# Eight-core encoder trunk: the next head's triangular factors formed amid the merging, own room for the lanes, head outputs through DRAM, and weight low parts on VectorE

### Which function is being tuned?

```python
def gated_deltanet_mixer(h, w_in, conv_w, A_log, dt_bias, out_norm_w, w_out):
    proj = h @ w_in                                       # B_IN_WIDTH = 4 * 1024 + 32
    qkv = jax.nn.silu(centred_conv(proj[..., :3 * DN_WIDTH], conv_w))     # 5 taps
    ...
    q = l2_normalize(...) * (DN_HEAD_DIM ** -0.5)
    k = l2_normalize(...)
    o_fwd = chunk_gated_delta(q, k, v, beta[:, :, 0], g[:, :, 0])
    o_bwd = chunk_gated_delta(q[:, ::-1], ..., g[:, ::-1, 1])[:, ::-1]
    o = o_fwd + o_bwd
    o = o * lax.rsqrt(jnp.mean(o * o, axis=-1, keepdims=True) + EPS) * out_norm_w
    o = o.reshape(B, S, DN_WIDTH) * jax.nn.silu(z)
    return o @ w_out

def chunk_gated_delta(q, k, v, beta, g):
    ...
    A = jnp.where(strict, jnp.einsum('bhncd,bhnsd->bhncs', kb, kc) * decay, 0.0)
    sol = lax.linalg.triangular_solve(A, rhs, left_side=True, lower=True, unit_diagonal=True)
    ...
    def step(state, xs):
        v_new = u_i - jnp.einsum('bhcd,bhde->bhce', w_i, state)
        out = jnp.einsum('bhcd,bhde->bhce', qd_i, state) + jnp.einsum('bhcs,bhse->bhce', qk_i, v_new)
        state = state * jnp.exp(gl_i)[..., None, None] + jnp.einsum('bhcd,bhce->bhde', kd_i, v_new)
        return state, out

def trunk(x, ...):                  # layer 0: dilated attention (not touched), layer 1: the above
    for i in range(DEPTH):
        h = rms_norm(x, norm_w[i])
        ...
```

### What was edited?

`make_low(h + 1)` and `token_factors(h + 1)` stand after the second rows' first two groups, ahead of the last rows; the keys are turned and multiplied earlier for it. `lanes` and `ltmp` get their own room in SBUF instead of lying over `xm`. Finished heads no longer stay in SBUF: the output goes to a ring of two, from there to DRAM, and the first six come back at once, over `decay`, in the last head. `finish(h)` and `gate_outputs(h)` follow the recurrence of their own head, amid the first convolution of head h + 2. VectorE forms the low parts of the heads' weight tiles from head 0's merging on: one amid the merging, two in steps 4 and 7 of the recurrence, one after the outputs.

```diff
+SPILLED = DH - 2
+SPLIT_STEPS = ((4, 2), (7, 3))
 ...
-        heads_by_slot = take(DH, OWN)
 ...
         o_dir = take(DIRS, IN_CH, P)
+        lanes = take(BLK, BLK)
+        ltmp = take(BLK * BLK // 4)
+        head_ring = take(2, OWN)
 ...
-        used[0] = inv_t0 + NU * P
-        lanes = take(BLK, BLK)
-        ltmp = take(BLK * BLK // 4)
+        heads_again = decay.rearrange("p u t -> p (u t)")[:, 0:SPILLED * OWN]...
 ...
 # TensorE
             def turn_keys(h, half):
 ...
-                if half == 0 and h > 1:
-                    pe.wait_ge(gated, h - 1 + HEAD_FREE)
             def turn_outputs(h):
-                pe.wait_ge(proj_evicted[0], B0 + 3 * (min(h + 2, DH - 1) + 1) + EV_FREE)
                 pe.wait_ge(oscaled, h + 1)
                 for c in range(OWN_CH):
-                    mm = pe.transpose(psum[0 if h + 1 < DH else 5][:, c * P:(c + 1) * P], ...
+                    mm = pe.transpose(o_bank[:, c * P:(c + 1) * P], o_own[:, c, :], ident[:, :])
                 def carry(g):
 ...
                     if h and g == 1:
-                        pe.wait_ge(osq_step, (h - 1) * O_STEPS + 1)
+                        pe.wait_ge(gated, h + HEAD_FREE)
 ...
-                    if h and g == 1:
-                        turn_outputs(h - 1)
-                if more:
-                    turn_keys(h + 1, 0)
-                second_rows(0)
-                if more:
-                    turn_keys(h + 1, 1)
-                second_rows(1)
+                    if more and g == 1:
+                        for half in range(2):
+                            turn_keys(h + 1, half)
+                for half in range(2):
+                    second_rows(half)
+                    if more:
+                        key_products(h + 1, half)
                 for g in range(UNIT_GROUPS):
                     last_rows(g)
                     if g + 2 < UNIT_GROUPS:
                         second_rows(g + 2)
-                    if more and g == 1:
-                        for half in range(2):
-                            key_products(h + 1, half)
 ...
                 if more:
                     end_of_front(h + 1, more > 1)
-                else:
-                    turn_outputs(h)
+                turn_outputs(h)
 # VectorE
+            def split(w, b):
+                dve.wait_ge(w_hi_done, w + (1 + W_FREE))
+                dve.wait_ge(w_lo_done, w + W_FREE)
+                dve.tensor_tensor(w_lo[:, b, :], w_raw[:, b, :], w_hi[:, b, :].bitcast(F32),
+                                  ALU.subtract).then_inc(w_lo_done, 1)
             def make_low(h, half):
 ...
+                if h:
+                    dve.wait_ge(carry_made, h * UNIT_GROUPS)
 ...
                 for g in range(UNIT_GROUPS):
                     add_rows(g, first_made, 4, first_out)
-                    if g == 0:
-                        if h:
-                            finish(h - 1)
-                        if h and more:
-                            convolve(h + 1, 1)
-                    if g == 1 and h:
-                        gate_outputs(h - 1)
+                    if g == 0 and h and more:
+                        convolve(h + 1, 1)
                 for g in range(2):
                     add_rows(g, second_made, 6, second_out)
+                if h and more:
+                    split(B0 + 4 * (h + 2) + 1, 1)
                 if more:
+                    token_factors(h + 1)
+                    for half in range(2):
+                        make_low(h + 1, half)
                     convolve(h + 1, 2, 0, 2)
 ...
-                    elif more and g == 1:
-                        token_factors(h + 1)
-                if more:
-                    for half in range(2):
-                        make_low(h + 1, half)
                 def background(i, part):
 ...
+                    if more > 1:
+                        for step, which in SPLIT_STEPS:
+                            if (step, 0) == (i, part):
+                                split(B0 + 4 * (h + 2) + which, which % 2)
 ...
                     rest_of_front(h + 1)
+                finish(h)
                 if more > 1:
-                    convolve(h + 2, 0)
-                if not more:
-                    finish(h)
-                    gate_outputs(h)
+                    convolve(h + 2, 0, 0, 2)
+                gate_outputs(h)
+                if more > 1:
+                    split(B0 + 4 * (h + 3), 0)
+                    convolve(h + 2, 0, 2, 3)
 # ScalarE
                 token_roots(h)
+                if h:
+                    output_rms(h - 1)
 ...
                 if more:
                     split(B0 + 4 * (h + 2) + 1, 1)
+                    take_raw(3, 1, h + 1)
 ...
-                    if g == 1 and h:
-                        output_rms(h - 1)
                     if g == 1 and more:
                         silu(h + 1, 0)
                 if more:
-                    take_raw(3, 1, h + 1)
-                    take_keys(h + 1, 0)
                     silu(h + 1, 1)
                     square_q(h + 1)
-                if more:
-                    take_keys(h + 1, 1)
+                    for half in range(2):
+                        take_keys(h + 1, half)
                     decays(h + 1, 0, NU if h == 0 else IN_UNITS)
 # GpSimd, in front(h, fill), three times
-                if fill:
+                if fill and h == 0:
                     split(...)
 # SyncE
+                if h > 1:
+                    sp.wait_ge(gated, h - 1 + HEAD_FREE)
+                    sp.dma_start(head_rows[:, h - 2, :], head_ring[:, h % 2, :]).then_inc(heads_spilled, 16)
 ...
+                sp.wait_ge(heads_spilled, SPILLED * 16)
+                sp.wait_ge(qkt_back, DH)
+                sp.wait_ge(qkm_done, DH)
+                sp.dma_start(heads_again, head_rows).then_inc(heads_back, 16)
```

More of the change, by code:

```diff
@@ L201, in program @@
         x1_rows = nc.dram_tensor("x1_rows", (P, KD, OWN), F32, kind="Internal").ap()
+        head_rows = nc.dram_tensor("head_rows", (P, SPILLED, OWN), F32, kind="Internal").ap()
         blocks = nc.dram_tensor("blocks", (NB, NU, BLK, BLK), F32, kind="Internal").ap()
@@ L271, in program @@
         heads0 = used[0]
-        heads_by_slot = take(DH, OWN)
-        assert used[0] <= ARENA
-        def head_out(h):
-            return heads_by_slot[:, (h + 1) % DH, :]
         gates_by_channel = sq[0:4 * DH, 0, :]
@@ L318, in program @@
         o_dir = take(DIRS, IN_CH, P)
-        assert used[0] <= heads0 + OWN
+        lanes = take(BLK, BLK)
+        ltmp = take(BLK * BLK // 4)
+        head_ring = take(2, OWN)
+        assert used[0] <= ARENA
         o_own = rhs
@@ L322, in program, with head_out @@
         qkm = take(IN_CH, P)
-        used[0] = inv_t0 + NU * P
-        lanes = take(BLK, BLK)
-        ltmp = take(BLK * BLK // 4)
-        assert used[0] <= b_end
+        heads_again = decay.rearrange("p u t -> p (u t)")[:, 0:SPILLED * OWN].rearrange("p (h t) -> p h t", t=OWN)
+        def head_out(h):
+            return heads_again[:, h, :] if h < SPILLED else head_ring[:, h % 2, :]
         used[0] = gt0
@@ L468, in program @@
         gated = sem("gated")
+        heads_spilled = sem("heads_spilled")
+        heads_back = sem("heads_back")
         own_step = sem("own_step")
@@ L854, in turn_outputs @@
             def turn_outputs(h):
-                pe.wait_ge(proj_evicted[0], B0 + 3 * (min(h + 2, DH - 1) + 1) + EV_FREE)
                 pe.wait_ge(oscaled, h + 1)
                 for c in range(OWN_CH):
-                    mm = pe.transpose(psum[0 if h + 1 < DH else 5][:, c * P:(c + 1) * P], o_own[:, c, :], ident[:, :])
+                    mm = pe.transpose(o_bank[:, c * P:(c + 1) * P], o_own[:, c, :], ident[:, :])
                 mm.then_inc(oh_turned, 1)
@@ L1607, in gate_outputs @@
                 dve.wait_ge(oh_turned, h + 1)
-                dve.scalar_tensor_tensor(out=head_out(h), in0=psum[0 if h + 1 < DH else 5][:, 0:OWN],
+                if h > 1:
+                    dve.wait_ge(heads_spilled, (h - 1) * 16)
+                dve.scalar_tensor_tensor(out=head_ring[:, h % 2, :], in0=o_bank[:, 0:OWN],
                                          scalar=onorm[:, 0:1], in1=z_silu[:, h % 2, :], op0=ALU.mult,
@@ L1986, in split_head @@
                 act.wait_ge(gated, k + (1 + HEAD_FREE))
+                if k < SPILLED:
+                    act.wait_ge(heads_back, 16)
                 act.activation(h_hi[:, k, 0:OWN], head_out(k), ACT.Copy).then_inc(h_hi_done, 1)
@@ L2162, in layer_b @@
                                        ALU.subtract).then_inc(h_lo_pool, 1)
+                pool.wait_ge(w_lo_done, B0 + B_TILES + 2 + W_FREE)
                 for i in range(2, O_TILES):
```

### Where does the old version spend its time?

How to read it: one execution, slowest core, us unless ns; L and a number is a source line. 1 busy time by engine, 2 the same in 40 slices (tenths; PEclk the granted TensorE clock), 3 DMA queues, 4 the chain that set the end, 5 groups by cost and what they waited for, 6 DMA issues and landing times. The chain is left out here.

```text
span 1506.9 us, 19117 instructions; the slowest of 8 cores (1493.4 to 1506.9 us)
## 1 busy us (share of the span) xinstructions
PE 1290.5 (86%) x7127; PEld 1106.5 (73%) x7127; DVE 875.5 (58%) x1692; ACT 595.4 (40%) x1397; POOL 331.8 (22%) x196
## 2 busy tenths in 40 slices
PE   3999999999999999985887688787969787886776
PEld 1788888888888888874756577676867777776655
DVE  5432355225522552245676868788787879697733
ACT  4344333443343334341335354435352534353412
POOL 1311112111211121103433222222221313122103
PEclk9999999999999999996989889898989898897779
DMA  7402201221021201114113121212121212121002
GB/s 206 80 29 71 57 29 42 58 56 44 29 56 52 61 32 39 33 48 142 56 42 87 48 60 43 56 34 52 28 67 32 67 24 62 32 56 37 11 28 84
DMA packets 75139, 81.77 MB, mean 54 GB/s; under 512 B 30848, under 2 KB 59656, under 8 KB 74792
## 3 DMA queue, kind: packets, MB, share of 16 engines
q1 hardware_dynamic: 75048, 80.55, 20.5%
HBM read 70.31 MB, written 10.22 MB: 53 GB/s over the span
## 5 line engine op out<-in xcount | busy, mean ns | idle before, releaser
L2072 POOL TENSOR_TENSOR w_lo<-w_raw,w_hi 128x1024 fp32r<-128x1024 f32 (+1 forms) x88 | 211.1, 2400 | 804.6 <-ACT w_hi L1713 804.6
L555 PE MATMUL bank<-h_hi,w_hi 128*128 128x512 f32 x672 | 275.6, 410 | 5.5 <-POOL w_lo L2072 5.5
L555 PE MATMUL bank<-h_hi,w_lo 128*128 128x512 f32 x672 | 265.4, 395 | 0.0
L555 PE MATMUL bank<-h_lo,w_hi 128*128 128x512 f32 x672 | 264.3, 393 | 0.0
L1167 DVE SCALAR_TENSOR_TENSOR arena<-bank,arena 128x384 f32<-128x384 f32 (+2 forms) x96 | 51.6, 538 | 250.7 <-PE bank L626 250.5
L555 PEld LDWEIGHTS bank<-h_hi,w_hi 128*128 128x128 f32 x672 | 128.0, 190 | 29.4 <-issue 6.2
L555 PEld LDWEIGHTS bank<-h_hi,w_lo 128*128 128x128 f32 x672 | 127.3, 189 | 28.1
L555 PEld LDWEIGHTS bank<-h_lo,w_hi 128*128 128x128 f32 x672 | 127.9, 190 | 22.8
L1392 DVE SCALAR_TENSOR_TENSOR arena<-arena,conv_w 128x1024 f32<-128x1024 f32 (+1 forms) x96 | 128.3, 1337 | 2.9
L1467 DVE TENSOR_TENSOR arena<-arena 48x30 f32<-48x30 f32 (+14 forms) x240 | 120.1, 500 | 9.4 <-DMA arena<-blocks 2.6
L1713 ACT ACTIVATE w_hi<-w_raw 128x1024 fp32r<-128x1024 f32 (+1 forms) x88 | 89.5, 1021 | 74.5 <-PE bank L555 43.4
(11 more groups left out here) (238 smaller groups left out, 2440.7 us busy)
## 6 DMA issues: line engine op xcount, KB each, us to landing
w_raw<-d_wA SPq DMA_DIRECT2D x40, 512.0 KB, 3.9
w_raw<-d_wB SPq DMA_DIRECT2D x40, 512.0 KB, 3.8
arena<-d_xT SPq DMA_DIRECT2D x16, 512.0 KB, 8.9
arena<-gate_rows SPq DMA_DIRECT2D x24, 256.0 KB, 6.4
arena<-xch SPq DMA_DIRECT2D x8, 528.0 KB, 4.7
xch<-arena SPq DMA_DIRECT2D x4, 528.0 KB, 5.9
xch<-arena SPq DMA_DIRECT2D x8, 264.0 KB, 4.8
arena<-bias_copies SPq DMA_DIRECT2D x16, 128.0 KB, 6.7
```

The costliest lines, as they stand in the source:

```text
L555: mm = pe.matmul(ps_proj[n][:, :], wt, ht, start=(r == 0), stop=(r == per - 1))
L2072: pool.tensor_tensor(w_lo[:, b, 0:n], w_raw[:, b, 0:n], w_hi[:, b, 0:n].bitcast(F32), ALU.subtract).then_inc(w_lo_done, 1)
```

### What were the times without the change?

| | before |
|---|---|
| time, lowest and highest of the two runs | 1507.94 and 1623.82 us |
| time of the profiled execution | 1508.78 us |
| its span (slowest core), and spans of all cores | 1506.9 us, 1493.4 to 1506.9 us |
| PE / DVE / ACT / POOL busy, share of the span | 86% / 58% / 40% / 22% |
| chain that ended last, by engine | PE 20%, DVE 19%, DMA 3%, issue 3%, ACT 2% |
| mean granted TensorE clock | 0.917 to 0.923 |
| one head in the middle (from one `make_low` to the next, 967.31 to 1048.89 us) | 81.6 us |

### What happened to the run time?

The kernel needs nearly the same time, 0.36% less.

The changed kernel takes 1502.46 us (median of 10 runs) beside 1507.11 us before (median of 9) on the same chip; the ratio is 0.9964, with a 95% interval of 0.9953 to 0.9975, so 5.4 us are gained (gains and losses are given here as the difference of two ratios times 1507 us). One run of each kernel was of the slower kind in which the cores of a die show a lower clock, and the ratio leaves those out. Forecast were 1496 us, a gain of 12 us.

The account below looks back on a forecast made before the run. VectorE was taken to set the pace between recurrences, with TensorE nearly full in the recurrence. Gains of 2.0 to 2.6 us a head, six heads in full, less friction, made 12 us of 1508: 1496 us, range 1472 to 1518.

Parts of the forecast that it names:

- 2.0 to 2.6 us a head in six heads: Sum of the gains between recurrences, in the recurrence and from the moved factors; less some friction, 12 us of 1508.
- GpSimd's splits make VectorE stand still, and without them 1.1 us net a head are gained between the recurrences: Between recurrences: stalls of about 2.0 and 1.5 us go, two VectorE splits of 1.2 us come; about 1.1 us gained.
- 1 us a head gained in the recurrence: Recurrence: two stalls of over 2 us become two 1.2 us operations; may free 2 us of VectorE, 1 us counted.
- the early factors gain 0.5 us a head: Factors (3.19 us) leave the place before the first fill, which waited 1.10 us, but delay the recurrence; 0.5 us gained.
- The path I named as the strongest to the other side: Factors (3.19 us) plus a 1.5 us wait delay every recurrence, savings hidden; 4.5 us in seven heads, 1540 us; slower by over 2%: 0.05.
- spill and return of the heads cost nothing on the path: Head loop: spilling the heads and bringing them back was counted as costing nothing on the path.

Follow-up runs that it names:

- the kernel with the narrow splits: The kernel before, with GpSimd's low parts for the heads' weight tiles formed in 8 of 1024 columns only and no split on VectorE; ratio 0.9731.

### Why was the prediction wrong?

The kernel came out 5.4 us faster (0.9964) where 12 us were forecast. That is the difference of two effects, and both were mis-sized: moving the splits (the forming of the weights' low parts) from GpSimd to VectorE gains 26 us when made alone (0.9825), and the new order takes 21 us of that back. The main cause of the small gain is where two things stand in the order: the next head's factors ahead of the merging's last rows, and ScalarE's eviction of the gate projection ahead of the merging's copies. With both put back and everything else of the change kept, the ratio is 0.9823, like that of the move of the low parts alone, 0.9825. With the factors alone put back it is 0.9870, so they are the larger part.

The forecast counted 2.0 to 2.6 us a head in six heads. Heads 1 to 5 did gain 2.1 us each, but that was luck: the move of the splits gave 4.6 us a head where 2.1 were counted, and the new order cost 2.5 where it was to gain 0.5. The count of heads failed too: only those five have the gain. Head 0 became 3.3 us longer, as its merging grew from 21.1 to 27.1 us, and head 6 0.3 us longer; with the factors put back head 0's merging took 21.0 us.

- **Step: GpSimd's splits make VectorE stand still, and without them 1.1 us net a head are gained between the recurrences.** The mechanism was right: the large convolution steps went from 7.23 to 5.20 us for four. The term was too small. For four small steps I expected 4 us without the split, as GpSimd's additions of the masks would still hold them; they took 2.05 us. In the kernel with the low parts alone moved, VectorE is further along and the masks fall on two other operations, which lose about 1.2 us together (0.82 and 1.18 us where 0.43 and 0.35 are usual). With the low parts alone moved, the merging shortened by 2.0 us.
- **Step: 1 us a head gained in the recurrence.** Too small as well: 2.5 us. I counted the stall of the split and left out what waited behind it on GpSimd. Before, the decayed keys of both directions (2.78 us) followed the last split (2.38 us) at once, and held VectorE's substitution until just before the outputs:

```profile
1007.37 0.34 DVE L1544 SCALAR_TENSOR_TENSOR arena<-bank,arena 128x128 f32<-128x128 f32 x1
1007.63 2.24 DVE L1467 TENSOR_TENSOR arena<-arena 48x130 f32<-48x130 f32 x1
1009.90 0.80 DVE L1471 TENSOR_TENSOR arena<-arena 48x130 f32<-48x130 f32 x1
1010.74 1.85 DVE L1467 TENSOR_TENSOR arena<-arena 48x108 f32<-48x108 f32 x1
1012.62 0.27 DVE L1471 TENSOR_TENSOR arena<-arena 48x108 f32<-48x108 f32 x1
```

  These are rows of VectorE's timeline of the kernel before; operations of 48x130 and 48x108 take 0.28 and 0.26 us (medians) where GpSimd is quiet. With no splits in its queue GpSimd forms the forward keys 28 us before the first sum of the outputs, where it was 5 us (means of 40 heads, with the low parts alone moved and before), so outside this end.
- **Step: the early factors gain 0.5 us a head.** This failed in its sign, and is the larger part of what was given back. I weighed a fill's wait of 1.10 us against a later start of the recurrence and counted 0.5 us gained. In fact VectorE's 3.19 us of factors, its wait of 0.7 us for ScalarE's decays, and ScalarE's key norms between two products of TensorE all came onto the path that ends the merging: TensorE stood 6.18 us within its last rows (6.1 us in the mean of 40 heads, 0.0 before), and saved 1.3 us of wait behind them. With the factors put back behind them the merging was 2.9 us shorter, the recurrence 1.2 us longer, and the ratio 0.9870 instead of 0.9964. The path I named as the strongest to the other side (every recurrence delayed by the factors and their wait) was this one, but I gave it 4.5 us in each of seven heads. By the kernel with the factors put back it costs 1.4 us in each of heads 1 to 5 and 4.1 us in head 0, 14 us in all.
- **Step left out: the eviction of the gate projection.** The sum put the pieces moved on ScalarE at nothing and gave no reason. Standing first, the eviction waits for the gated outputs and has its table load of 1.28 us in front of the copies, and the merging's first copies wait behind it (2.01 us of TensorE). Put back alone it brings 0.9938; put back together with the factors 0.9823 instead of 0.9870. The intervals of each pair overlap, so its size is loose; the heads' periods (0.4 and 2.1 us shorter) point the same way.
- **Step: spill and return of the heads cost nothing on the path.** Right as far as the intervals tell (4 to 6 us to either side): with all of it kept and only the two placements undone, the ratio was 0.9823 (0.9783 to 0.9862), and without it 0.9825.

Which operations suffer tells how GpSimd's work costs VectorE time. In the heads of the kernel before and of the changed order with GpSimd's splits, taken over all cores, convolution steps of 128x1024 have a median of 1.28 us alone and 2.00 us (up to 3.51) beside a GpSimd operation on two inputs, and the substitution's operations of 48x234 take 0.40 us alone and 2.48 beside it. Operations of VectorE that take an input from a PSUM bank keep their time, 0.34 against 0.34 us for 128x128 and 0.68 against 0.69 for 128x512, and beside GpSimd's memset the convolution's median stays at 1.27. One kind with a single large input loses too: the convolution's first operation of 128x256 (TENSOR_SCALAR) takes 0.35 us alone and 1.19 us (median, up to 2.44) beside such an operation. The Trainium skill, "SBUF — State Buffer", section "Who interferes with whom", says that VectorE and GpSimd share one pair of SBUF ports, that this pair is an exclusive lock, and that a VectorE operation with two SBUF inputs meets only a GpSimd operation that reads SBUF. The trace agrees with that in the steps and the substitution (two SBUF inputs), the operations with a PSUM input and the memset. The Trainium skill, "GPSIMD Engine Reference", section "Engine selection", puts GpSimd at about half of VectorE's speed for elementwise work on two inputs; the trace agrees, with 2.38 us against 1.22 us for the same split.

TensorE's granted clock moved too, and what it adds isn't settled. Two heads of the kernel with the low parts alone moved, core 3, merging and recurrence of each (the columns: stretch, its us, busy us with instructions of TensorE's products, its weight loads, VectorE, ScalarE and GpSimd, granted clock, DMA share, GB/s):

```profile
1016.79:1039.51 22.72, 16.33 (x135) 15.15 (x135) 20.26 (x34) 14.19 (x41) 2.13 (x2) 1.00 0.25 62
1039.51:1084.29 44.78, 42.17 (x229) 35.65 (x230) 33.65 (x98) 15.43 (x35) 6.79 (x8) 0.92 0.13 37
1091.22:1116.92 25.70, 19.15 (x134) 17.97 (x134) 21.00 (x34) 14.58 (x41) 2.33 (x2) 0.87 0.27 60
1116.92:1162.22 45.30, 42.08 (x229) 35.47 (x230) 33.04 (x98) 15.38 (x35) 6.79 (x8) 0.92 0.13 35
```

The merging took 22.7 us at a granted clock of 1.00 in one head and 25.7 us at 0.87 in the next. Averaged over 40 heads, TensorE was at its lower level (1.2 GHz) for 7.9 us of each merging before, 4.6 us with the low parts moved, and 7.2 us in the changed kernel. Part of what a shorter wait brings may therefore come by way of the clock, and part of the losses too; whether the clock falls because of the waits or lengthens them was not separated.

### What carries over to other kernels?

Where VectorE sets the pace, count the time of GpSimd's two-input operations as lost to VectorE's operations on SBUF inputs, and follow GpSimd's queue behind the one that is moved: here GpSimd's splits cost 40 us of 1507 and cost 14 us on VectorE. Before a piece is moved ahead in an order, list what it waits for on the other engines; the wait moves with it. Here 3.19 us of factors in front of the last rows cost the merging 2.9 us, and behind them they cost the recurrence only 1.2. When a change has two parts, time each alone: this one hid a gain of 26 us and a loss of 21 us in a difference of 5. And look at the first and the last pass of a loop by themselves: the middle heads gained 2.1 us each while head 0 lost 3.3.

### What did the runs show of the hardware?

VectorE operations that read PSUM lost nothing beside GpSimd (0.34 against 0.34 us), while operations on two SBUF inputs with about a tenth of the split's elements lost over 2 us each (0.40 against 2.48 us), as much as the large convolution steps did (1.28 against up to 3.51 us). The loss does not go with the size of VectorE's operation; it is near the 2.4 us of GpSimd's. GpSimd's operation of 8 columns took 0.20 us at its shortest and 0.77 to 0.79 us in all 48 cases that began within a large convolution step of VectorE, which looks as if GpSimd waited too. Beside the substitution's operations of 48x150 and 48x228 it stayed at 0.20 us, so when it waits isn't settled:

```profile
1074.37 0.20 POOL L2072 TENSOR_TENSOR w_lo<-w_raw,w_hi 128x8 fp32r<-128x8 f32 x1 [13.39 <-ACT w_hi L1713]
...
1085.65 0.78 POOL L2072 TENSOR_TENSOR w_lo<-w_raw,w_hi 128x8 fp32r<-128x8 f32 x1 [8.39 <-ACT w_hi L1713]
```

These are rows of GpSimd's timeline in the kernel with the narrow splits, core 3.
